# Prompt attention of a hybrid decoder layer: 16-bit products for scores and values, probabilities turned as packed pairs of halves

## The chip, the cores and the metric

The kernel runs on one core of a Trainium2 chip. Its engines are TensorE (PE; the loads of its stationary operand stand apart as PEld), VectorE (DVE), ScalarE (ACT), GpSimd (POOL) and SyncE (SP), which here only issues DMAs. Each engine carries out its own instructions in order and waits on semaphores for the others. The metric is the device time of one execution in microseconds (us); lower is better.

## The reference, cut to what matters

One decoder layer for a prompt of 1024 tokens and for eight short samples. The change touches the attention of the prompt (head group A: eight query heads, two key heads, head size 128, ALiBi, each query keeping its 256 best keys by an indexer) and the projection of its queries:

```python
def dsa_attend(q, qi, wi, q_pos, k, v, ki, k_pos, topk):
    ...
    s = jnp.einsum('btkgd,btskd->btkgs', qg, k_sel) * (HEAD_DIM ** -0.5)
    dist = (q_pos[None, :, None] - sel_pos).astype(f32)
    s = s - slopes[None, None, :, :, None] * dist[:, :, None, None, :]
    s = jnp.where(valid[:, :, None, None, :], s, -jnp.inf)
    p = jax.nn.softmax(s, axis=-1)
    o = jnp.einsum('btkgs,btskd->btkgd', p, v_sel)
    ...
# mixer_layer: mix = concatenate([o_a * silu(gate_a), ...]); y = x + mix @ w_out
```

The kernel doesn't gather: it computes all scores up to the diagonal and adds a very large negative distance where a key was not chosen. All is float32.

## The kernel before, in words

The program is six blocks, one after the other; all engines meet between two of them. Block A normalises, block B projects (45 chunks of 128 columns of the input weight, each as three 16-bit products, line 644, with the indexer and the state-space layer between them), block C does the gated linear unit and the attention into the memory tokens, block D the prompt attention, block E the samples, block F the output projection.

Block B. A chunk's weight is scaled and cut into a 16-bit high part by ACT (lines 772 and 776) and a low part by POOL (line 917) one chunk ahead. Results leave PSUM through ACT (line 784) into `zst` and go to DRAM. The eight chunks of queries are 13, 14, 17, 18, 21, 22, 25 and 26.

Block C transposes keys and values to token order (line 1343), and POOL scales the keys (line 1321). SP loads the queries of the first two tiles.

Block D works on units: unit u is a tile t of 128 queries and one key head g, so 16 units, four query heads each; tile t sees (t + 1) blocks of 128 keys. A head goes through this chain:
- PE: scores of all keys of the tile, float32, in PSUM (line 1587), two PSUM places for two heads;
- DVE: adds slope times distance and writes `lg` (line 1654; two buffers), then the negated row maximum (line 1658);
- ACT: the exponential with row sums into `pr` (line 1623); DVE inverts the sum (line 1637), ACT writes a diagonal matrix with the inverse (line 1611).

Then, for each block of keys k of the unit: "turn" k is four float32 products of the probabilities with the diagonals (line 1561), which transpose and divide at once, into one of two PSUM places; a copy of 128x512 to `prT` follows, on ACT for even and on DVE for odd blocks, counted over the whole stage (line 1604); "value" k is one float32 product of 512 columns, with the values as stationary operand (line 1572). When all are added, DVE multiplies the result into the gate (line 1669).

The order is written out by hand. In step s the heads of unit s go through the first part while the turns and values of unit s - 1 are done. `steps` lists these as turn 0, turn 1, value 0, turn 2, value 1, ... and cuts the list into one piece for each of the four heads j; on every engine the piece of head j stands behind head j's own work:

```python
cut = [len(todo) * j // 4 for j in range(5)]          # PE: scores of head j, then todo[j]
if s and j == 0: pe.wait_ge(p_ready, GQA * s)         # all heads of the unit before are through
exp(hh); diagonal(hh - 1); copies of todo[j]          # ACT, in this order
```

The text writes T3 for turn 3 and V3 for value 3, and counts blocks k from 0 within a unit. SP loads queries two tiles ahead, and then the keys of the first two samples (lines 1692 to 1694). POOL prepares `dist` for the tiles from 2 on (lines 1529 and 1530) and afterwards makes small constants for block E (lines 1539 to 1551).

## Time and profile before

| | |
|---|---|
| median of three runs | 2072.8 us (2068.49 to 2073.71) |
| the profiled execution | 2071.27 us, its span 2069.7 us |
| busy in the span | PE 1858.3 us (90%), DVE 1096.8 (53%), ACT 839.5 (41%), POOL 293.7 (14%) |
| mean granted TensorE clock | 0.956 of 2.4 GHz |
| block D | 1303.5 to 1535.1 us of the span |

A row of a group of instructions reads: line, engine, operation, what it writes <- what it reads, its size, the count | busy us, mean ns of one | idle time of the engine ahead of it and what ended it. A float32 matmul stands in the trace as two records, a transpose and a 16-bit product as one. Records of matmuls overlap (each is modelled to its end), so what one costs in a row of them is the distance from start to start.

### The profile page before, as it was taken

Reading aid. Unit: us, or ns where it says so; the run is one execution under the profiler, and the core shown is the slowest. Engines: PE = TensorE matmul, PEld = TensorE weight load, DVE = VectorE, ACT = ScalarE, POOL = GpSimd, SP = SyncE. Lnnn points to the kernel's source line nnn. Section 1 sums busy time; section 2 is a strip of 40 time slices with the busy share of each in tenths; the row PEclk is TensorE's granted clock in tenths of the full one; section 3 lists DMA queues with packets and bytes.
Section 4 is the critical chain, followed back from the end, with each engine's and each line's share of the span. In section 5 each row is a group of like instructions: output and inputs, shape, how many; then the busy total and the mean of one; then the engine's idle time right before and its main releaser. Section 6 shows DMA issues by size and latency. Waiting matters only on the chain. (4 is left out here: it accounts for less than half of the span.)

```text
span 2069.7 us, 31722 instructions
## 1 busy us (share of the span) xinstructions
PE 1858.3 (90%) x12951; PEld 1267.6 (61%) x12951; DVE 1096.8 (53%) x2047; ACT 839.5 (41%) x1447; POOL 293.7 (14%) x182
## 2 busy tenths in 40 slices
PE   5979999997999999999999797898888459898997
PEld 3555555554666666666666457555455138787886
DVE  5544045558777866867765025665535762221225
ACT  4454467663344334434343004543336153342431
POOL 3012211111112111211121001220013040000000
PEclk9989999998999999999999899999999669999999
DMA  7522211113232222223211452102027021212124
GB/s 274 168 82 62 79 50 63 42 42 90 67 90 70 82 80 78 68 80 86 80 62 55 170 205 63 31 21 56 1 58 264 29 82 63 63 63 63 63 70 182
DMA packets 186952, 175.92 MB, mean 85 GB/s; under 512 B 27382, under 2 KB 168342, under 8 KB 184054
## 3 DMA queue, kind: packets, MB, share of 16 engines
q1 hardware_dynamic: 166742, 133.18, 20.6%
q10 hardware_dynamic: 14496, 22.95, 3.0%
q0 software_dynamic: 5568, 17.72, 2.5%
q8 instruction: 106, 1.74, 0.3%
q14 instruction: 40, 0.33, 0.0%
HBM read 139.65 MB, written 34.17 MB: 84 GB/s over the span
## 5 line engine op out<-in xcount | busy, mean ns | idle before, releaser
L644 PE MATMUL ps<-h,w 128*128 128x352 f16 (+2 forms) x6096 | 948.4, 316 | 6.4 <-POOL w L917 6.1
L644 PEld LDWEIGHTS ps<-h,w 128*128 128x128 f16 (+1 forms) x6096 | 597.4, 99 | 340.4 <-issue 15.3
L2140 PE MATMUL ps<-w_f,m 128*128 128x256 f16 x3072 | 351.0, 278 | 33.1 <-POOL w_f L2079 16.9
L2140 PEld LDWEIGHTS ps<-w_f,m 128*128 128x128 f16 x3072 | 304.5, 100 | 78.0 <-POOL w_f L2079 17.9
L917 POOL TENSOR_TENSOR w<-wb,w 128x2048 f16<-128x2048 f32 (+1 forms) x45 | 186.6, 4147 | 859.1 <-ACT w L776 859.1
L784 ACT ACTIVATE zst<-ps,unit 128x352 f32<-128x352 f32 (+1 forms) x112 | 63.1, 576 | 327.7 <-PE ps L644 303.6
L1116 DVE MAX8 m<-score 128x8 f32<-128x1024 f32 (+2 forms) x192 | 171.6, 894 | 5.7
L2205 DVE SCALAR_TENSOR_TENSOR y_room<-ps,unit_f,x_f 128x256 f32 (+1 forms) x64 | 31.0, 484 | 266.2 <-PE ps L2140 241.8
L1117 DVE MATCH_REPLACE8 score<-m,score 128x1024 f32<-128x1024 f32 (+2 forms) x192 | 168.1, 876 | 0.0
L1108 DVE SCALAR_TENSOR_TENSOR score<-room,wis,score 128x1024 f32<-128x1024 f32 (+5 forms) x90 | 92.3, 1026 | 79.4 <-ACT room L839 74.3
L758 ACT ACTIVATE absolute<-wb 128x512 bf16<-128x512 f32 (+1 forms) x180 | 112.3, 624 | 35.3 <-DMA wb<-in_w_in_dram 25.0
L772 ACT ACTIVATE wb<-wb,unit 128x2048 f32<-128x2048 f32 (+1 forms) x45 | 89.5, 1988 | 69.1 <-DVE unit L931 69.1
L2274 ACT ACTIVATE qi_s<-y_room 128x256 bf16 (+3 forms) x72 | 29.7, 413 | 199.9 <-DVE y_room L2205 196.9
L1623 ACT ACTIVATE pr<-lg,nmx_d 128x128 f32<-128x128 f32 (+7 forms) x64 | 49.5, 774 | 126.6 <-DVE nmx_d L1658 123.9
L839 ACT ACTIVATE room<-ps,qk_unit 128x1024 f32<-128x1024 f32 (+5 forms) x96 | 76.2, 844 | 55.6 <-PE ps L665 55.1
L1572 PE MATMUL ps<-prT,kv_tok 128*128 128x512 f32 x144 | 78.0, 628 | 19.7 <-ACT prT L1604 13.0
L1561 PEld LDWEIGHTS ps<-inv_d,pr 128*128 128x128 f32 x576 | 75.2, 196 | 28.5 <-issue 17.4
L776 ACT ACTIVATE w<-wb 128x2048 f16<-128x2048 f32 (+1 forms) x45 | 85.3, 1896 | 4.3 <-ACT wb L772 0.4
L1561 PE MATMUL ps<-inv_d,pr 128*128 128x128 f32 x576 | 76.9, 280 | 4.6 <-ACT inv_d L1611 4.5
L928 DVE TENSOR_REDUCE unit<-ps 128x1 f32<-128x4 f32 x45 | 7.2, 161 | 136.2 <-PE ps L627 135.7
L1587 PE MATMUL ps<-kT,v_or_q 128*128 128x512 f32 (+3 forms) x192 | 75.0, 505 | 3.1 <-ACT inv_d L1611 1.7
L1334 PE MATMUL ps<-yT,w_glu_sb 128*128 128x512 f32 (+1 forms) x192 | 63.8, 496 | 13.7 <-DMA w_glu_sb<-in_w_glu_dram 13.7
(409 smaller groups left out, 1813.2 us busy)
## 6 DMA issues: line engine op xcount, KB each, us to landing
wb<-in_w_in_dram SPq DMA_DIRECT2D x44, 1024.0 KB, 5.2
z_scratch<-zst ACTq DMA_DIRECT2D x32, 528.0 KB, 2.7
score<-in_w_out_dram SPq DMA_DIRECT2D x8, 2048.0 KB, 11.6
y_room<-z_scratch SPq DMA_DIRECT2D x8, 1056.0 KB, 17.5
w_kv<-in_w_mem_kv_dram POOLq DMA_DIRECT2D x16, 512.0 KB, 4.3
x_in<-in_x_prompt_dram SPq DMA_DIRECT2D x8, 1024.0 KB, 4.9
x_f<-in_x_prompt_dram SPq DMA_DIRECT2D x8, 1024.0 KB, 5.3
out_y_p_dram<-y_room SPq DMA_DIRECT2D x8, 1024.0 KB, 3.9
```

The costliest lines, as they stand in the source:

```text
L644: last = nc.tensor.matmul(ps[0:m, n, 0:w], w16[:, b, pw_, k, 0:m], h16[:, ph, k, t0:t0 + w], start=(k == 0 and i == 0), stop=(k == KT - 1 ...
L758: nc.scalar.activation(absolute[:, :, 0:w], wb[:, b, 4 * k:4 * k + 4, 0:w], ACT.Abs, accum_out=size[:, b, k:k + 1]).then_inc(w_summed, 1)
L772: nc.scalar.activation(src, src, ACT.Copy, scale=unit[:, c % 4, 1:2]).then_inc(act_link, 1)
L776: nc.scalar.activation(high, src, ACT.Copy).then_inc(w_high, 1)
L839: nc.scalar.activation(rel[:, a, 0:(t + 1) * P], src, ACT.Relu, scale=qk_unit[:, 1 + i:2 + i]).then_inc(act_read, 1)
L917: nc.gpsimd.tensor_tensor(w16[:, b, 1, :, 0:w], wb[:, b, :, 0:w], w16[:, b, 0, :, 0:w], ALU.subtract).then_inc(w_split, 1)
L1108: STT(out=sc, in0=r, scalar=wi, in1=sc, op0=ALU.mult, op1=ALU.add).then_inc(acc_done, 1)
L1116: link(nc.vector.max(out=m8[:], in_=sc))
L1117: link(nc.vector.match_replace(out=sc, in_to_replace=m8[:], in_values=sc, imm_value=REPLACED))
L1561: last = nc.tensor.matmul(ps[:, 4 + gk % 2, j * P:(j + 1) * P], pr[:, u % 2, j, k * P:(k + 1) * P], inv_d[:, u % 2, j, :], start=True, sto ...
L1572: nc.tensor.matmul(ps[:, 6 + u % 2, :], v_, prT[:, gk % 2, :, :].rearrange("p j n -> p (j n)"), start=(k == 0), stop=(k == t)).then_inc(o_ ...
L2140: last = nc.tensor.matmul(ps[:, bank(b, t), 0:SLAB], m16[:, mp, k, t * P:(t + 1) * P], w16[:, b, wp, k, :], start=(k == 0 and j == 0), sto ...
```

## The change: what it does

Queries, keys and values of the prompt become pairs of 16-bit numbers (high and low part, in a common unit), and every product of block D three 16-bit products: high by high, high by low, low by high.

- Block B: a chunk of queries leaves PSUM by two copies on ACT, a 16-bit one into `z16` and a float32 one into `q_all`, and POOL subtracts to get the low part behind its work on the next weight; ACT waits for that before it stores. The sample columns are stored apart.
- Block C: DVE computes the units and cuts the keys into `k16`; POOL's scaling of the keys is gone.
- Block D: the values are cut at its start (ACT, then DVE). Scores are three 16-bit products for each 512 keys. `lg` has three buffers; the exponential is written back into `lg`; the bias takes one more small DVE instruction (`nb`). ACT writes the high half of each probability into every second 16-bit place of `p_words` (`high`), POOL the low half into the others. A turn is four transposes of these float32 words; a value is three 16-bit products that read every second 16-bit place of `prT`. The cut of the list is [0, 0, 1/3, 2/3, 1], the wait for the unit before stands at head 1, and DVE copies only one block in four. The sums divide at the end: DVE inverts four sums at once, SP writes them to DRAM and reads them back spread over the partitions, and POOL multiplies (`scale_mix`). `dist` moves into `kv_tok` with two buffers and is prepared between POOL's other work; the key loads of the samples and POOL's constants move to the stage's end.

```diff
 (block B)
+            def evac_q(c, n, sub):
+                ...
+                nc.scalar.activation(z16[:, sub, 0, t0:t0 + w_p], ps[:, n, 0:w_p], ACT.Copy, scale=Z_SHIFT)
+                ...
+                nc.scalar.activation(q_all[:, t0:t0 + w_p], ps[:, n, 0:w_p], ACT.Copy, scale=Z_SHIFT).then_inc(z_evac, 1)
...
+                if c in Q_HEAD:
+                    act.wait_ge(q_split, 3 * (Q_ORDER.index(c) + 1))
+                    act.dma_start(z_dram[c - FIRST_Z, :, SEQ:TOK], zst[:, sub, SEQ:TOK]).then_inc(z_stored[sub], 16)
+                    act.dma_start(q_dram[Q_HEAD[c]], z16[:, sub]).then_inc(z_stored[sub], 16)
...
 (block C, DVE, behind the gated linear unit)
+            for g in range(N_KV):
+                src = kT[:, g, 0:SEQ]
+                link(TSC(k16[:, 0, g, :], src, inv_unit[:, 0:1], None, ALU.mult))
+                nc.vector.scalar_tensor_tensor(out=k16[:, 1, g, :], in0=src, scalar=inv_unit[:, 0:1], in1=k16[:, 0, g, :],
+                                               op0=ALU.mult, op1=ALU.subtract)
...
 (block D)
-            cut = [len(todo) * j // 4 for j in range(5)]
+            cut = [0] + [len(todo) * j // 3 for j in range(4)]
...
+            pool.wait_ge(v_split, 2)
+            for s, (t, g) in enumerate(UNITS):
+                n = (t + 1) * P
+                for j in range(GQA):
+                    hh = GQA * s + j
+                    if g == 0 and j == 3 and t + 1 in IDX_TILES:
+                        prepare(t + 1)
+                    pool.wait_ge(p_high, hh + 1)
+                    nc.gpsimd.tensor_tensor(halves[:, s % 2, j, 0:n, LOW], lg[:, hh % LG, 0:n], halves[:, s % 2, j, 0:n, HIGH],
+                                            ALU.subtract).then_inc(p_ready, 1)
+                    if j == 1 and s >= 2:
+                        scale_mix(s - 2)
+            for u in range(len(UNITS) - 2, len(UNITS)):
+                scale_mix(u)
...
-                    last = nc.tensor.matmul(ps[:, 4 + gk % 2, j * P:(j + 1) * P], pr[:, u % 2, j, k * P:(k + 1) * P],
-                                            inv_d[:, u % 2, j, :], start=True, stop=True)
+                    last = nc.tensor.transpose(ps[:, 4 + gk % 2, j * P:(j + 1) * P], pw[:, u % 2, j, k * P:(k + 1) * P], ident[:])
...
-                v_ = kv_tok[:, k, 256 + g * P:256 + (g + 1) * P]
-                nc.tensor.matmul(ps[:, 6 + u % 2, :], v_, prT[:, gk % 2, :, :].rearrange("p j n -> p (j n)"),
-                                 start=(k == 0), stop=(k == t)).then_inc(o_mm, 1)
+                half = slice(g * P, (g + 1) * P)
+                for i, (vs, part) in enumerate(((0, HIGH), (0, LOW), (1, HIGH))):
+                    last = nc.tensor.matmul(ps[:, 6 + u % 2, :], v16[:, vs, k, half], halvesT[:, gk % 2, :, part],
+                                            start=(k == 0 and i == 0), stop=(k == t and i == 2))
...
-                            last = nc.tensor.matmul(ps[:, 2 * (hh % 2) + x0 // 512, 0:w], q_t[:, t % 2, GQA * g + j, :],
-                                                    kT[:, g, x0:x0 + w], start=True, stop=True)
+                            for i, (qs, ks) in enumerate(((0, 0), (0, 1), (1, 0))):
+                                last = nc.tensor.matmul(ps[:, 2 * (hh % 2) + x0 // 512, 0:w], q16[:, t % 2, qs, GQA * g + j, :],
+                                                        k16[:, ks, g, x0:x0 + w], start=(i == 0), stop=(i == 2))
...
-                    if s and j == 0:
+                    if s and j == 1:
                         pe.wait_ge(p_ready, GQA * s)
...
-                if kind == "turn" and gk % 2 == parity:
+                if kind == "turn" and (gk % 4 == 1) == vector:
...
+            def high(hh):
+                s, j = hh // GQA, hh % GQA
+                n = (UNITS[s][0] + 1) * P
+                act.wait_ge(exp_done, hh + 1)
+                ...
+                nc.scalar.activation(halves[:, s % 2, j, 0:n, HIGH], lg[:, hh % LG, 0:n], ACT.Copy).then_inc(p_high, 1)
+            nc.scalar.activation(v16[:, 0, :, :], kv_tok[:, 0:QT, 256:512], ACT.Copy, scale=inv_unit[:, 1:2]).then_inc(v_split, 1)
...
-                        nc.scalar.activation(pr[:, s % 2, j, 0:n], lg[:, hh % 2, 0:n], ACT.Exp, bias=nmx[:, hh:hh + 1],
+                        nc.scalar.activation(lg[:, hh % LG, 0:n], lg[:, hh % LG, 0:n], ACT.Exp, bias=nb[:, hh:hh + 1], scale=logit_unit[:, GQA * g + j:GQA * g + j + 1],
                                              accum_out=rs[:, hh:hh + 1]).then_inc(exp_done, 1)
-                        if j:
-                            diagonal(hh - 1)
-                    copy_turned(act, nc.scalar.copy, s - 1, todo[j], 0)
+                        if hh:
+                            high(hh - 1)
+                    elif j == 0:
+                        high(HEADS - 1)
+                    copy_turned(act, nc.scalar.copy, s - 1, todo[j], False)
```

What the new cut and the new wait do to PE is seen in step 15 (the scores of the last unit, and the turns and values of unit 14, with eight key blocks). PE before, from the scores of the step's first head to those of its third (L1587 scores, L1561 turns, L1572 values):

```order
L1587 MATMUL ps<-kT,v_or_q 128x512 x2
L1561 MATMUL ps<-inv_d,pr 128x128 x8
L1572 MATMUL ps<-prT,kv_tok 128x512
L1561 MATMUL ps<-inv_d,pr 128x128 x4
L1587 MATMUL ps<-kT,v_or_q 128x512 x2
L1572 MATMUL ps<-prT,kv_tok 128x512
L1561 MATMUL ps<-inv_d,pr 128x128 x4
L1572 MATMUL ps<-prT,kv_tok 128x512
L1561 MATMUL ps<-inv_d,pr 128x128 x4
L1587 MATMUL ps<-kT,v_or_q 128x512 x2
```

PE in the same step of the changed kernel, from the scores of the first two heads to those of the fourth (L1677 scores, L1649 turns, L1660 values):

```order
L1677 MATMUL ps<-k_room,v_or_q 128x512 x12
L1649 MATMUL ps<-ident,p_words 128x128 x8
L1660 MATMUL ps<-prT,v 128x512 x3
L1649 MATMUL ps<-ident,p_words 128x128 x4
L1660 MATMUL ps<-prT,v 128x512 x3
L1677 MATMUL ps<-k_room,v_or_q 128x512 x6
L1649 MATMUL ps<-ident,p_words 128x128 x4
L1660 MATMUL ps<-prT,v 128x512 x3
L1649 MATMUL ps<-ident,p_words 128x128 x4
L1660 MATMUL ps<-prT,v 128x512 x3
L1649 MATMUL ps<-ident,p_words 128x128 x4
L1677 MATMUL ps<-k_room,v_or_q 128x512 x6
```

Before, the first piece is T0 T1 V0 T2 and the second V1 T3 V2 T4; now the first head has none, the second T0 T1 V0 T2 V1, and the third T3 V2 T4 V3 T5. ACT in step 15 before, its four heads (L1623 exponential, L1611 diagonal, L1604 copy):

```order
L1623 ACTIVATE pr,rs_d<-lg,nmx_d 128x1024
L1604 COPY prT<-ps 128x512 x2
L1623 ACTIVATE pr,rs_d<-lg,nmx_d 128x1024
L1611 ACTIVATE inv_d<-ident,rinv_d 128x128
L1604 COPY prT<-ps 128x512
L1623 ACTIVATE pr,rs_d<-lg,nmx_d 128x1024
L1611 ACTIVATE inv_d<-ident,rinv_d 128x128
L1604 COPY prT<-ps 128x512
L1623 ACTIVATE pr,rs_d<-lg,nmx_d 128x1024
L1611 ACTIVATE inv_d<-ident,rinv_d 128x128 x2
```

ACT in step 15 of the changed kernel (L1719 exponential of a head, L1708 `high` of the head before it, L1697 copy):

```order
L1719 ACTIVATE lg,rs_d<-lg,nb_d,logit_unit 128x1024
L1708 ACTIVATE p_words<-lg 128x1024
L1719 ACTIVATE lg,rs_d<-lg,nb_d,logit_unit 128x1024
L1708 ACTIVATE p_words<-lg 128x1024
L1697 COPY prT<-ps 128x512 x2
L1719 ACTIVATE lg,rs_d<-lg,nb_d,logit_unit 128x1024
L1708 ACTIVATE p_words<-lg 128x1024
L1697 COPY prT<-ps 128x512 x2
L1719 ACTIVATE lg,rs_d<-lg,nb_d,logit_unit 128x1024
L1708 ACTIVATE p_words<-lg 128x1024
L1697 COPY prT<-ps 128x512 x2
```

A full-width `high` now stands between each exponential and the copies of the head's piece, and the last head's `high` is behind the exponential of the next step's first head.

## Rows read from the trace of the kernel before

**Rows 1.** Windows of block D, for tiles 0, 5, 6 and 7, then its tail (us from the span's start).

```profile
core 0: us, PE busy (x) PEld busy (x) DVE busy (x) ACT busy (x) POOL busy (x), PEclk, DMA share, GB/s
1303.50:1312.00 8.50, 6.35 (x26) 4.59 (x27) 5.08 (x24) 6.10 (x24) 8.04 (x5) 0.80 0.06 15
...
1388.00:1422.50 34.50, 31.03 (x144) 20.13 (x143) 21.02 (x32) 12.88 (x29) 5.93 (x21) 1.00 0.07 15
1422.50:1470.50 48.00, 39.97 (x163) 24.20 (x162) 23.38 (x32) 14.87 (x32) 0.00 (x0) 0.93 0.17 50
1470.50:1518.50 48.00, 42.22 (x182) 25.99 (x181) 26.22 (x33) 14.69 (x28) 0.00 (x0) 0.96 0.00 1
1518.50:1535.10 16.60, 15.52 (x82) 10.24 (x82) 4.30 (x7) 3.41 (x8) 0.00 (x0) 1.00 0.00 1
```

**Rows 2.** Timeline of step 15: start, duration (us), engine, line, what.

```profile
1493.12 1.88 PE L1587 MATMUL ps<-kT,v_or_q 128*128 128x512 f32 x4
1495.04 1.22 DVE L1654 SCALAR_TENSOR_TENSOR lg<-dist,ps 128x1024 f32<-128x1024 f32 x1 [1.03 <-PE ps L1587]
...
1497.55 1.15 ACT L1623 ACTIVATE pr<-lg,nmx_d 128x1024 f32<-128x1024 f32 x1 [4.19 <-DVE nmx_d L1658]
...
1498.69 0.56 ACT L1604 COPY prT<-ps 128x512 f32<-128x512 f32 x1
...
1499.31 1.65 PE L1572 MATMUL ps<-prT,kv_tok 128*128 128x512 f32 x2 [2.52 <-ACT prT L1604]
...
1508.05 1.88 PE L1587 MATMUL ps<-kT,v_or_q 128*128 128x512 f32 x4
...
1513.27 1.88 PE L1587 MATMUL ps<-kT,v_or_q 128*128 128x512 f32 x4
```

**Rows 3.** Groups of instructions in block D, shapes apart.

```profile
L1604 ACT COPY prT<-ps 128x512 f32<-128x512 f32 x36 | 20.3, 565 | 12.6 <-PE ps L1561 12.6
...
L1654 DVE SCALAR_TENSOR_TENSOR lg<-dist,ps 128x1024 f32<-128x1024 f32 x8 | 9.8, 1221 | 20.0 <-PE ps L1587 20.0
...
L1623 ACT ACTIVATE pr<-lg,nmx_d 128x128 f32<-128x128 f32 x8 | 3.2, 397 | 6.1 <-DVE nmx_d L1658 5.9
L1530 POOL TENSOR_TENSOR dist<-dist,kmq 128x1024 f32<-128x1024 f32 x1 | 2.4, 2357 | 0.1
...
L1654 DVE SCALAR_TENSOR_TENSOR lg<-kmq,ps 128x128 f32<-128x128 f32 x8 | 2.3, 282 | 2.3 <-PE ps L1587 2.3
```

**Rows 4.** The costliest groups of the whole span.

```profile
L644 PE MATMUL ps<-h,w 128*128 128x352 f16 (+2 forms) x6096 | 948.4, 316 | 6.4 <-POOL w L917 6.1
...
L917 POOL TENSOR_TENSOR w<-wb,w 128x2048 f16<-128x2048 f32 (+1 forms) x45 | 186.6, 4147 | 859.1 <-ACT w L776 859.1
...
L776 ACT ACTIVATE w<-wb 128x2048 f16<-128x2048 f32 (+1 forms) x45 | 85.3, 1896 | 4.3 <-ACT wb L772 0.4
```

**Rows 5.** Timeline, transposes of block C.

```profile
1272.10 0.85 PEld L1381 LDWEIGHTS ps<-ident,w_glu_sb 128*128 128x128 f32 x8 [1.26 <-DVE w_glu_sb L1441]
```

**Rows 6.** Windows: a restart in step 15, transposes of block C, two of block E.

```profile
1500.00:1503.00 3.00, 3.00 (x11) 2.28 (x10) 0.00 (x0) 0.30 (x1) 0.00 (x0) 0.50 0.00 0
1243.00:1249.00 6.00, 5.16 (x40) 3.97 (x39) 1.31 (x3) 4.68 (x10) 0.00 (x0) 1.00 0.00 0
...
1660.00:1700.00 40.00, 19.09 (x94) 12.07 (x95) 31.41 (x23) 25.08 (x25) 24.68 (x8) 0.57 0.24 82
```

**Rows 7.** Timeline of POOL: its constants for block E, first and last.

```profile
1390.89 0.18 POOL L1539 IOTA qrow<- 1x32 f32 x1
...
1394.65 0.57 POOL L1551 IOTA dist_e<- 128x516 f32 x1
```

**Rows 8.** Timeline of ACT and POOL around a chunk's end in block B.

```profile
638.39 0.55 ACT L784 ACTIVATE zst<-ps,unit 128x352 f32<-128x352 f32 x1 [6.61 <-PE ps L644]
...
640.11 2.00 ACT L772 ACTIVATE wb<-wb,unit 128x2048 f32<-128x2048 f32 x1 [1.17 <-DVE unit L931]
...
644.19 4.08 POOL L917 TENSOR_TENSOR w<-wb,w 128x2048 f16<-128x2048 f32 x1 [17.41 <-ACT w L776]
```

More of the change, by code:

```diff
@@ L69 @@
 Z_SHIFT = 2.0 ** -12
+LOG_P = 14.0 * float(np.log(2.0))
 def load_chunk(eng, io, wb, w_loaded, c):
@@ L516, in block_b @@
         low_done = sem("low_done")
+        q_split = sem("q_split")
+        Q_HEAD = {c: (col - OFF_Q) // P for c, (col, _) in enumerate(CHUNKS) if OFF_Q <= col < OFF_K}
+        Q_ORDER = list(Q_HEAD)
         acc_done = sem("acc_done")
@@ L547, in stores @@
         def stores(c):
-            return 1 + (c - FIRST_U) // 2
+            return 1 + sum(2 if x in Q_HEAD else 1 for x in range(c - 2, FIRST_U - 1, -2))
         def turn(c):
@@ L827, in evac_z @@
                     evac(c, n, [(zst[:, sub, t0:t0 + w], every, slice(0, w))], ACT.Silu if gate else ACT.Copy)
+            def evac_q(c, n, sub):
+                t0, w = PIECES[n]
+                w_p = min(w, SEQ - t0)
+                if n == 0 and Q_ORDER.index(c):
+                    act.wait_ge(q_split, 3 * Q_ORDER.index(c))
+                act.wait_ge(z_ready, before(c) + (n + 1))
+                nc.scalar.activation(z16[:, sub, 0, t0:t0 + w_p], ps[:, n, 0:w_p], ACT.Copy, scale=Z_SHIFT)
+                if n == 2:
+                    nc.scalar.activation(zst[:, sub, SEQ:TOK], ps[:, n, w - NS:w], ACT.Copy, scale=unit[:, c % 4, 2:3])
+                nc.scalar.activation(q_all[:, t0:t0 + w_p], ps[:, n, 0:w_p], ACT.Copy, scale=Z_SHIFT).then_inc(z_evac, 1)
             def relu_pair(c, i):
@@ L917, in _ @@
                 nc.gpsimd.tensor_tensor(w16[:, b, 1, :, 0:w], wb[:, b, :, 0:w], w16[:, b, 0, :, 0:w], ALU.subtract).then_inc(w_split, 1)
+                if c - 1 in Q_HEAD:
+                    for n in range(3):
+                        t0, w = PIECES[n]
+                        mine = slice(t0, min(t0 + w, SEQ))
+                        pool.wait_ge(z_evac, before(c - 1) + (n + 1))
+                        nc.gpsimd.tensor_tensor(z16[:, (c - 1 - FIRST_U) % 2, 1, mine], q_all[:, mine], z16[:, (c - 1 - FIRST_U) % 2, 0, mine],
+                                                ALU.subtract).then_inc(q_split, 1)
         @block.vector
@@ L1316, in _ @@
                                          pattern=[[-1, SEQ]], channel_multiplier=1))
-            pool.wait_ge(kv_turned, QT + 1)
-            for g in range(N_KV):
-                link(nc.gpsimd.tensor_scalar(kT[:, g, 0:SEQ], kT[:, g, 0:SEQ], SCALE, None, ALU.mult))
         @block.tensor
@@ L1479, in block_d @@
+        q16 = v["q16"]
+        v16 = sb("v16", [P, 2, QT, N_KV * HEAD_DIM], F16)
+        LG = 3
+        lg = sb("lg", [P, LG, SEQ])
+        pw = sb("p_words", [P, 2, GQA, SEQ])
+        prT = sb("prT", [P, 2, GQA * P])
+        halves = pw[:].rearrange("p b j n -> p (b j n)").bitcast(F16).rearrange("p (b j n s) -> p b j n s", b=2, j=GQA, s=2)
+        halvesT = prT[:].rearrange("p b n -> p (b n)").bitcast(F16).rearrange("p (b n s) -> p b n s", b=2, s=2)
+        LOW, HIGH = 0, 1
         HEADS = QT * N_HEADS
```

173 lines of the change are left out of this document (108 added, 65 removed).

## The prediction, made before the changed kernel had run

> **What bounds the kernel now.** The page's busy shares come first: PE is busy for 90% of the span, so a part of the program matters by what PE does or waits for in it. The windows of block D show it busy for most of every tile [rows 1]: 40.0 of 48 us in tile 6, 42.2 of 48 in tile 7, 31.0 of 34.5 in tile 5, with ACT and DVE at a third to a half. The stage is 231.6 us long, 1303.5 to 1535.1.
>
> The timeline of step 15 says what the waits are [rows 2]. Its first head is a chain through all engines: scores at 1493.12, DVE's add at 1495.04, exponential at 1497.55, ACT's copy of turn 0 at 1498.69, V0 at 1499.31, so 6.2 us until PE goes on, and PE had been idle for 2.5. The third and fourth heads are 5.22 us apart (1508.05 to 1513.27). That is pure PE work: two float32 score products and two values at 0.86 each (four records of 512 columns in 1.88 us with the last one's drain, 1.72 without [rows 2]), which leaves 0.89 for each of two turns. There every value's copy was made in the piece before, so nothing that stands behind this head's exponential is needed. The whole step takes 25.3 us (1493.1 to 1518.4). The same counting gives 6.2 for the chain, 1.7 for V0 and T2 and 3 x 5.22, 23.6 us; the rest is a half clock behind the gap (below). So PE work and the chain of the first head set block D.
>
> **PE's work in block D falls.** A 16-bit product of 352 columns costs 948.4 us / 6096 = 0.156 us [rows 4]; 512 columns are 0.22. Three make 0.65 in place of 0.86 for a value and for 512 columns of scores. Four transposes cost 0.43 (0.85 for eight [rows 5]) in place of 0.89 for a turn. A key block of turn and value goes from 1.75 to 1.10 us, 72 of them: 47 us less. Scores: 72 x 512 columns, 15 us less. If PE stayed the bound, that would be the gain. It doesn't.
>
> **The chain of a head grows.** By rows 3, with n from 128 to 1024 and a line between: DVE's add and its maximum are 0.28 to 1.22 us each, the exponential 0.40 to 1.15. The small `nb` instruction has no row here; I take 0.2 with its handover (0.1 to 0.4, the ends from the shortest rows of DVE, the add of 128 columns at 0.28 above all). `high` isn't in the trace: ACT's nearest are the copy of 512 at 0.565 [rows 3] and the 16-bit cast of 2048 at 1.90 [rows 4], so 1.0 at 1024 (0.9 to 1.15). `low` on POOL: 2.1 (half of 4.15 for 2048 [rows 4]) to 2.36 [rows 3]; I take 2.2 at 1024.
>
> Step 15, counted from E, the end of PE's last value of the step before, without clock effects:
> - Heads 0 and 1. Scores 1.28, handover 0.2, add and maximum 2.5, `nb` 0.2: exponential at E + 4.2, done at 5.35. Only then comes `high` of the last head of the unit before (6.45), then its `low` on POOL (8.7), and all turns wait for it. T0 at 8.75, its copy ends at 10.05, V0 at 10.75, T2 11.2, V1 11.85. Before, heads 0 and 1 took 9.3 + 5.2 = 14.5 us, so here 2.7 are won.
> - Head 2, piece T3 V2 T4 V3 T5: V3 needs the copy of T3, which stands on ACT behind this head's exponential and `high`. By rows 2 that is 6.2 us for exponential and copy, less 0.44 for the shorter scores, plus 0.2 and 1.0 to 1.1: 7.05. V3 and T5: 8.15.
> - Head 3, piece V4 T6 V5 T7 V6 V7: V6 needs the copy of T6 in the same way: 7.05 + 2 x 0.65 = 8.35. Before, heads 2 and 3 took 10.4 us together; now 16.5.
>
> Sum 28.35 us against 25.3 before. The same walk, with each tile's widths, its pieces, and who copies which block (DVE one in four, whose copy stands behind the maximum alone), gives for step 14 27.2, 13 23.3, 12 19.6, 11 19.0, 10 17.4, 9 16.7, 8 15.3, 7 13.55, 6 11.15, 5 9.55, 4 9.1, 3 7.55, 2 6.9, 1 5.5, 0 3.2. For tiles: tile 7 55.6 (before 48), tile 6 42.9 (48), tile 5 36.4 (34.5), tiles 4 to 1 89.8 (76), tile 0 8.7 (8.5): 233.4 against 215. In narrow tiles fixed parts of the chain (handovers, `nb`, two ACT passes, POOL) weigh most; in tile 6 the old cut was itself unlucky, so little is lost there.
>
> **Start and tail of block D.** The values' high part is an ACT pass of 2048 elements, 1.9 [rows 4], and the low part a DVE pass at 1.05 ns an element [rows 3], 2.3, both ahead of DVE's first add: +4.3 us. Tail: `high` 1.1 and `low` 2.2, then eight blocks at 1.10 with 0.8 for the first copy, DVE 0.9, and then, new at the end, POOL's multiplication of 512 columns (1.3) and the constants, 1390.9 to 1395.2, 4.3 us [rows 7]: 19.5 against 16.6. The SP traffic (sums out and back, queries, the samples' keys, some 14 us of issue) has a whole unit of 28 us to hide under; if it had not, it would cost up to 14.
>
> Block D without clock effects: 4.3 + 233.4 + 19.5 = 257, +25.7 us against 231.6.
>
> **The clock.** After an idle time of 2.5 us PE ran at granted 0.50, 1.2 GHz, from 1500 to 1503 [rows 6]: about 3.9 us at half speed, 1.95 us lost. In the changed stage PE is idle that long two or three times a step: 6.2 us ahead of T0, 4.2 and 3.6 us ahead of V3 and V6 in step 15. I count 24 such gaps; 12 in the wide tiles at 1.9, and 12 in the narrow ones, where only 1 us or so of PE work follows on the chain, at 0.9: +34 us. Bounds: nothing if the gaps are judged short, and 77 if the clock never rises (68 us of PE work on the chain and 9 in the tail, doubled).
>
> The clock needs one thing weighed. Transposes become half of the turn work, and in the trace before, a stretch of almost only transposes (36 of 40 instructions, 5.2 of 6 us busy) kept granted 1.00 [rows 6]. The Trainium skill ("TensorE: Matmul & The Clock Gate", Part 4) says that transpose mode doesn't count as busy in the same way for the clock. By the row the transposes don't lower it; by the page the changed stage would be near the half-clock rival below.
>
> **Blocks B and C.** A chunk of queries costs ACT three more passes of about 0.5 and a wait for POOL's last 320 columns (0.7). Between a chunk's last copy and the next split ACT idles for 1.17 us anyway [rows 8], and the weight's low part is ready at 648.3, and the next chunk is 144 products of 0.156 us away, at about 661: 12 us of cover, 0 cost (up to 1 us each for 8 chunks if that were wrong). The keys' cut is 4.6 us of DVE while PE and ACT turn keys and values; 0. POOL's scaling was hidden too: 0.
>
> **Strided halves.** Values read every second 16-bit place. No row shows it; bounds are 0.65 us a value and twice that. I take 0.65, the rate of rows 4, and keep 1.3 as a rival. The Trainium skill ("SBUF — State Buffer", on cachelines) lets a step of two 16-bit elements run free, which by itself would leave the sum as it is.
>
> **Sum.** Made against the profiled execution: 2071.3 + 25.7 + 34 = 2131 us. The median of the runs is 1.5 above the profiled one: 2132.
>
> **Rivals.**
> 1. The chain is covered (faster). If the copies were made in time in heads 2 and 3, each of these would take only ACT's 3.6 us at full width, and only the wait ahead of T0 would stay. Its 16 waits sum to 110 us, ACT's pieces to 71, start and tail 24: 205, 27 less, 2046. For it: PE work falls by 62 us and three `lg` buffers let DVE run ahead. Against: ACT carries out its list in order, and the copy of T3 stands behind this head's exponential.
> 2. Half clock for all of block D. If every gap comes before the clock has risen, the stage is 257 + 77: 2175. For it: a stretch of block E with PE busy 19 of 40 us was granted 0.57 [rows 6]. Against: the bursts in step 15 are over 4 us.
> 3. Strided values at half rate: 0.65 more for some 38 values on the chain, +25: 2157.
> 4. The change does its work and both sides cancel (no clock loss, chain some 20 us shorter than counted): 2065 to 2079.
>
> **How the numbers follow.** Forecast (chain plus a partly halved clock, 2132, its own range 2100 to 2165) 0.68; rival 1 0.10; rival 2 0.09; rival 3 0.08; rival 4 0.05. Half of rival 4 is within 0.3% (6 us, about what a measurement here can tell from no change), most of the rest slower: faster 0.11, same 0.04, slower 0.85. The range leaves out rival 1, rival 4 and little above: 2092 to 2176.
>
> **What would show it.** Right: block D about 290 us long; step 15 about 28 us or more, with PE's idle time ahead of L1649 ended by POOL's L1616, and ahead of L1660 by ACT's copies L1697; granted clock in it 0.6 to 0.8; PE busy under 60%. Small constants of POOL right ahead of block E. Blocks A, B, C, E and F unchanged within 3 us. Wrong: PE's bound kept with short waits (block D under 230 us), a copy that doesn't wait for `high`, or time lost in block B by PE waiting for POOL's low part of a weight.

## The result and the profile after

The changed kernel takes 2138.5 us (median of 4 runs, 2132.3 to 2140.0) against 2072.4 for the kernel before in the same job: 1.0316 times as long, 95% interval 1.0292 to 1.0341. The forecast was 2132, so slower by about as much as was worked out; but two errors of opposite sign stand in that sum.

The page of the profiled execution (span 2138.3 us), its busy times and the granted clock in 40 slices:

```profile
PE 1833.8 (86%) x12831; PEld 1238.3 (58%) x12831; DVE 1114.4 (52%) x2078; ACT 892.9 (42%) x1498; POOL 423.0 (20%) x284
...
PE   4979999997999999999998885566567638999997
...
PEclk9989999998999999999999997888768858999999
```

The weak slices lie in block D, 1307.6 to 1617.5 us. Windows of it, cut as in [rows 1] (tile 0 with the start of the stage, tiles 5, 6, 7, and the tail; us, busy us and count of each engine, granted clock, DMA share, GB/s):

```profile
core 0: us, PE busy (x) PEld busy (x) DVE busy (x) ACT busy (x) POOL busy (x), PEclk, DMA share, GB/s
1307.60:1322.50 14.90, 5.40 (x31) 3.07 (x32) 8.85 (x26) 8.70 (x25) 3.21 (x7) 0.56 0.04 7
1433.00:1476.20 43.20, 26.10 (x126) 15.20 (x125) 20.92 (x31) 20.43 (x32) 22.39 (x13) 0.84 0.14 25
1476.20:1528.40 52.20, 33.82 (x141) 18.02 (x140) 23.05 (x31) 23.60 (x34) 26.06 (x13) 0.77 0.11 21
1528.40:1596.40 68.00, 40.78 (x154) 20.16 (x152) 25.88 (x32) 26.90 (x36) 21.05 (x10) 0.73 0.15 43
1596.40:1617.50 21.10, 11.28 (x57) 7.02 (x56) 2.97 (x5) 3.74 (x7) 8.89 (x24) 0.74 0.05 13
```

Tile 7 went from 48.0 us with PE busy for 42.2 to 68.0 with 40.8; no other engine is busy for half of it. The timeline of step 15 shows the holes (start, duration, and in brackets the idle time ahead with what ended it):

```profile
1561.95 4.49 PE L1677 MATMUL ps<-k_room,v_or_q 128*128 128x512 f16 x12
...
1567.57 1.24 ACT L1719 ACTIVATE lg<-lg,nb_d,logit_unit 128x1024 f32<-128x1024 f32 x1 [7.73 <-DVE nb_d L1758]
...
1568.81 1.32 ACT L1708 ACTIVATE p_words<-lg 128x1024 f16<-128x1024 f32 x1
...
1570.20 2.36 POOL L1616 TENSOR_TENSOR p_words<-lg,p_words 128x1024 f16<-128x1024 f32 x1 [8.85 <-ACT p_words L1708]
...
1572.62 1.97 PE L1649 MATMUL ps<-ident,p_words 128*128 128x128 f32 x8 [6.19 <-POOL p_words L1616]
...
1574.41 1.43 PE L1660 MATMUL ps<-prT,v 128*128 128x512 f16 x3
...
1576.80 1.46 PE L1677 MATMUL ps<-k_room,v_or_q 128*128 128x512 f16 x6
...
1581.11 1.24 ACT L1719 ACTIVATE lg<-lg,nb_d,logit_unit 128x1024 f32<-128x1024 f32 x1 [4.21 <-DVE nb_d L1758]
...
1582.35 1.32 ACT L1708 ACTIVATE p_words<-lg 128x1024 f16<-128x1024 f32 x1
...
1583.54 1.03 ACT L1697 COPY prT<-ps 128x512 f32<-128x512 f32 x2
...
1584.15 1.46 PE L1660 MATMUL ps<-prT,v 128*128 128x512 f16 x3 [4.34 <-ACT prT L1697]
...
1586.26 2.77 PE L1677 MATMUL ps<-k_room,v_or_q 128*128 128x512 f16 x6
...
1594.92 1.66 PE L1660 MATMUL ps<-prT,v 128*128 128x512 f16 x6 [3.46 <-ACT prT L1697]
```

Read it against [rows 2]. There the third and fourth heads followed each other at PE's own pace, 5.22 us. Here PE goes idle three times a step: 6.19 us until POOL has the last low half, and 4.34 and 3.46 until a copy is made that stands on ACT behind an exponential and a `high`. So three marks of the forecast are there: a step well over 28 us, PE's idle time ahead of L1649 ended by L1616, and ahead of L1660 by L1697. Groups of block D, shapes apart, that answer to [rows 3] (count | busy us, mean ns | idle time ahead, what ended it):

```profile
L1649 PE MATMUL ps<-ident,p_words 128*128 128x128 f32 x288 | 56.7, 343 | 72.1 <-POOL p_words L1616 72.1
...
L1660 PE MATMUL ps<-prT,v 128*128 128x512 f16 x216 | 74.1, 463 | 39.2 <-ACT prT L1697 37.1
...
L1616 POOL TENSOR_TENSOR p_words<-lg,p_words 128x1024 f16<-128x1024 f32 x8 | 18.8, 2358 | 38.8 <-ACT p_words L1708 38.8
...
L1758 DVE TENSOR_SCALAR nb_d<-nmx_d,logit_unit 128x1 f32<-128x1 f32 x64 | 13.7, 214 | 2.3
...
L1708 ACT ACTIVATE p_words<-lg 128x1024 f16<-128x1024 f32 x8 | 10.6, 1329 | 0.0
L1753 DVE SCALAR_TENSOR_TENSOR lg<-kv_tok,slope_d,ps 128x1024 f32<-128x1024 f32 x8 | 10.2, 1278 | 18.2 <-PE ps L1677 18.2
...
L1719 ACT ACTIVATE lg<-lg,nb_d,logit_unit 128x1024 f32<-128x1024 f32 x8 | 9.9, 1240 | 37.9 <-DVE nb_d L1758 37.8
```

`high` takes 1.33 us where 1.0 was taken (bounds 0.9 to 1.15), the exponential 1.24 where it was 1.15, DVE's add 1.28 where it was 1.22, `low` 2.36 where 2.2 was taken.

The spans differ by 68.6 us. Stage by stage (after less before, rounded): block D +78.3 (309.9 against 231.6), the end of block B and block C +4.1, from there to block F's first large product +4.1, and from that to the end -17.8 (381.2 against 399.0). The last was not foreseen at all. Block F has the same code in both kernels: a loop of three rounds, two slabs of columns in each, and two more slabs behind it. In the trace of before PE stands still where the loop jumps back to its start. This is the first jump:

```profile
1775.95 1.49 PE L2130 MATMUL ps<-w_f,m 128*32 128x256 f16 x48
1780.51 0.80 PE L2140 MATMUL ps<-w_f,m 128*128 128x256 f16 x3 [3.07 <-DVE y_room L2190]
1783.85 16.39 PE L2140 MATMUL ps<-w_f,m 128*128 128x256 f16 x137 [2.54 <-issue]
```

"issue" is a wait for nothing that the profile shows. For the first halt it names DVE's adds (L2190), but after the change PE starts the same product at 1863.68, before those adds have begun (1864.35). The same pair comes at the second jump, at 1875.30 (3.26) and 1879.72 (3.62). After the change PE has no idle time at these places. In the kernel before, the DMA engines move almost nothing around the first halt (first window); behind the second one, and behind that of the second jump, they are full and the clock is at its lower level:

```profile
1776.00:1780.00 4.00, 1.44 (x49) 1.15 (x48) 3.73 (x7) 2.75 (x5) 0.00 (x0) 0.96 0.01 4
...
1783.80:1787.00 3.20, 3.15 (x18) 2.33 (x18) 0.00 (x0) 0.00 (x0) 0.00 (x0) 0.58 1.10 343
1879.70:1883.00 3.30, 3.28 (x16) 2.29 (x16) 0.00 (x0) 0.00 (x0) 0.00 (x0) 0.50 1.09 348
```

The page counts what the instruction queue fetched, first for before, then for after:

```profile
q8 instruction: 106, 1.74, 0.3%
```

```profile
q8 instruction: 87, 1.43, 0.3%
```

The difference lies at the loop. In 160 us around the two jumps, 1740 to 1900 before and 1830 to 1990 after, the same count is:

```profile
q8 instruction: 16, 0.26, 0.7%
```

```profile
q8 instruction: 2, 0.03, 0.1%
```

### The profile page after: what moved, and what is told of

Its sections match the earlier page's. It is cut to its first block and busy times, and to the rows that moved or that the text cites. A ratio compares the mean times of both kernels' runs of the same rounds, so it can differ in the third digit from the quotient of the medians.

```text
span 2138.3 us, 31729 instructions
## 1 busy us (share of the span) xinstructions
PE 1833.8 (86%) x12831; PEld 1238.3 (58%) x12831; DVE 1114.4 (52%) x2078; ACT 892.9 (42%) x1498; POOL 423.0 (20%) x284
## 5 line engine op out<-in xcount | busy, mean ns | idle before, releaser
L2239 PE MATMUL ps<-w_f,m 128*128 128x256 f16 x3072 | 345.8, 276 | 20.7 <-POOL w_f L2178 16.7
L2239 PEld LDWEIGHTS ps<-w_f,m 128*128 128x128 f16 x3072 | 302.0, 99 | 62.7 <-POOL w_f L2178 17.8
L797 ACT ACTIVATE zst<-ps,unit 128x352 f32<-128x352 f32 (+1 forms) x88 | 49.9, 583 | 255.3 <-PE ps L657 230.6
L1616 POOL TENSOR_TENSOR p_words<-lg,p_words 128x128 f16<-128x128 f32 (+7 forms) x64 | 90.0, 1410 | 289.1 <-ACT p_words L1708 288.9
L1649 PE MATMUL ps<-ident,p_words 128*128 128x128 f32 x288 | 56.7, 343 | 72.1 <-POOL p_words L1616 72.1
L1719 ACT ACTIVATE lg<-lg,nb_d,logit_unit 128x128 f32<-128x128 f32 (+7 forms) x64 | 55.5, 867 | 126.9 <-DVE nb_d L1758 126.2
L1660 PE MATMUL ps<-prT,v 128*128 128x512 f16 x216 | 74.1, 463 | 39.2 <-ACT prT L1697 37.1
L1649 PEld LDWEIGHTS ps<-ident,p_words 128*128 128x128 f32 x288 | 46.0, 180 | 88.8 <-POOL p_words L1616 77.8
L1677 PE MATMUL ps<-k_room,v_or_q 128*128 128x512 f16 (+3 forms) x288 | 73.1, 404 | 11.5 <-DVE lg L1753 6.0
L1753 DVE SCALAR_TENSOR_TENSOR lg<-kv_tok,slope_d,ps 128x384 f32<-128x384 f32 (+5 forms) x48 | 45.4, 945 | 65.9 <-PE ps L1677 64.5
## 6 DMA issues: line engine op xcount, KB each, us to landing
score<-in_w_out_dram SPq DMA_DIRECT2D x8, 2048.0 KB, 10.6
```

What stands on the lines that cost most here:

```text
L1616: nc.gpsimd.tensor_tensor(halves[:, s % 2, j, 0:n, LOW], lg[:, hh % LG, 0:n], halves[:, s % 2, j, 0:n, HIGH], ALU.subtract).then_inc(p_rea ...
L1649: last = nc.tensor.transpose(ps[:, 4 + gk % 2, j * P:(j + 1) * P], pw[:, u % 2, j, k * P:(k + 1) * P], ident[:])
L2239: last = nc.tensor.matmul(ps[:, bank(b, t), 0:SLAB], m16[:, mp, k, t * P:(t + 1) * P], w16[:, b, wp, k, :], start=(k == 0 and j == 0), sto ...
```

## The experiments

All are told by one table. D is from the first scores to block E's first product, E from there to block F's first large product, F from there to the end of the span, all from the profiled execution. The ratio is to the kernel before on the same chip.

```
run                        median   ratio  95% interval      D      E      F
before                     2072.4   1                      231.6  135.5  399.0
after                      2138.5   1.0316 1.0292-1.0341   309.9  139.6  381.2
e1_high_first              2096.3   1.0103 1.0081-1.0126   265.4  139.7  381.2
e2_cut_in_four             2174.8   1.0482 1.0456-1.0508   343.6  140.9  381.0
e3_both                    2101.1   1.0127 1.0105-1.0150   272.6  139.7  381.2
e4_kept_busy               2137.6   1.0303 1.0280-1.0326   296.2  135.8  393.8
e5_pass_in_before          2090.0   1.0075 1.0052-1.0098   248.2  139.1  398.4
e6_no_high                 2086.9   1.0070 1.0052-1.0088   261.0  137.0  379.9
e7_copies_first            2069.5   0.9989 0.9973-1.0004   241.0  139.0  380.1
e8_and_constants           2062.3   0.9944 0.9920-0.9967   237.0  137.6  381.3
e9_scores_ahead            2054.1   0.9909 0.9873-0.9945   224.6  141.0  381.2
e10_copies_before_high     2052.7   0.9905 0.9875-0.9935   224.1  140.7  381.1
f1_before_plus             2053.8   0.9908 0.9873-0.9943   231.7  142.8  381.2
f2_after_plus              2161.6   1.0431 1.0391-1.0470   311.7  143.7  395.8
```

E wanders between 135.5 and 143.7 us with the same code, so small differences between totals say little; D and F are read by themselves.

**The order of ACT's list (e1_high_first).** My theory is that the change costs time by what stands behind what; the rival is that an engine's own work, or the clock, sets the stage.

```diff
+                        if hh:
+                            high(hh - 1)
                         act.wait_ge(nb_ready, hh + 1)
...
-                        if hh:
-                            high(hh - 1)
```

> Changed kernel, but ACT makes the high halves of a head (high, 1.33 us at 1024 columns) ahead of the next head's exponential, while it waits for nb, and no more behind it. Theory (order of ACT's list: everything in a piece stands behind exponential plus high): T0's wait for POOL's low part shortens by nearly one exponential and one high (about 2.5 us at full width), V3 and V6 of step 15 by 1.3 each, so step 15 takes 29 to 30 us in place of 34.4; block D 265 to 280 us in place of 310, the whole 2095 to 2110. Rival (PE's granted clock or an engine's own work sets the stage): the same waits come elsewhere and block D falls by under 10 us, the whole 2128 or more.

Measured: block D 265.4, 44.5 us less, with the very same instructions; the whole 2096.3. Its groups in block D:

```profile
L1660 PE MATMUL ps<-prT,v 128*128 128x512 f16 x216 | 71.2, 448 | 52.4 <-ACT prT L1697 40.8 <-DVE prT L1697 11.5
...
L1649 PE MATMUL ps<-ident,p_words 128*128 128x128 f32 x288 | 51.7, 320 | 33.6 <-POOL p_words L1616 33.6
```

The wait for POOL's low half fell from 72.1 to 33.6 us. Step 15 took 28.8 us (1522.16 to the end of V7 at 1550.9) in place of 34.4. The theory stands. But part of the wait only moved: that ahead of the values, for copies, grew from 39.2 to 52.4 us, since the first copy of a step still stands behind an exponential. And 15.7 us of the gain are PE's busy time (165.2 us against 180.9), at a granted clock of 0.82 in place of 0.77.

**The old cut (e2_cut_in_four, e3_both).**

```diff
-            cut = [0] + [len(todo) * j // 3 for j in range(4)]
+            cut = [len(todo) * j // 4 for j in range(5)]
...
-                    if s and j == 1:
+                    if s and j == 0:
                         pe.wait_ge(p_ready, GQA * s)
```

> Changed kernel, but a unit's turns and values are cut over four heads as before the change, not over heads 1 to 3. Theory (chain): head 0 of a step now also waits for POOL's low part of the unit before, but every later head carries fewer dependent pieces: 26 to 28 us counted for step 15 without clock against 28.35, so block D within 295 to 312 us and the whole 2122 to 2142. Rival (the cut into three was what the low part's delay needs): PE waits at head 0 for exponential, high and low, 8.7 us, and then each later head still waits once: block D over 325 us, the whole over 2150.

> Changed kernel with both: high ahead of the next exponential, and the cut over four heads. Theory (chain): with high early the low part is ready 4 to 5 us after a step's start, so head 0 can carry turns: step 15 about 26 to 27 us, block D 250 to 270 us, the whole 2080 to 2100, a little below the one with high ahead alone. Rival (cut of three is needed in any case): slower than the one with high ahead alone by 10 us or more.

The first missed: 343.6 us, which was the rival's case. PE's wait ahead of L1649 for POOL grew from 72.1 to 94.1, that for ACT's copies from 37.1 to 44.1. With the low half 10.7 us late in a step, whatever head 0 carries waits with it. With `high` early the old cut costs 7.2 us in block D (272.6 against 265.4) where I expected a gain of some us. PE's wait for the low half is 53.4 us there against 33.6, its wait for copies 39.2 against 52.4: even an early `high` leaves the low half too late for turns in head 0, and that costs more than the shorter pieces give back. The cut over three heads was a sound answer to the late low half, and it is not where the time went.

**The clock (e4_kept_busy).**

```diff
+                        fill(ps[:, 4 + gk % 2, :], 5 * (UNITS[s - 1][0] + 1) // 2)
                         pe.wait_ge(p_ready, GQA * s)
...
+                            pe.wait_ge(s_read, GQA * s + j)
+                            fill(ps[:, 2 * ((j + 1) % 2), :], 3 * (UNITS[s - 1][0] + 1) // 2)
                         (turn if kind == "turn" else value)(s - 1, k)
```

> Changed kernel with products added on PE that nothing reads: 20 of 512 columns in tile 7 (fewer in narrower tiles) while PE waits for the low part ahead of T0, and 12 while it waits for the late copy in heads 2 and 3. Theory (a part of the loss is the clock that falls in PE's idle times, counted as 34 us): granted clock in block D near 1.00, block D 15 to 45 us shorter than 310, the whole 2095 to 2125. Rival (the clock loss is off the chain): granted clock up but block D within 8 us, or longer where the added products end later than what PE waited for.

The total is that of the changed kernel (2137.6; expected were 2095 to 2125), and by it alone one would say that the clock costs nothing. The stages say otherwise: block D is 13.7 us shorter, though PE carries out 284 products more, 66.8 us of them, and block F is 12.6 longer (393.8), for the reason that f1 and f2 show below. One row over block D, of the kernel before, of the changed one and then of this one:

```profile
1303.50:1535.10 231.60, 204.16 (x912) 129.06 (x912) 133.96 (x244) 92.04 (x228) 28.51 (x31) 0.97 0.09 25
```

```profile
1307.60:1617.50 309.90, 180.91 (x792) 98.45 (x792) 139.54 (x243) 137.92 (x247) 141.65 (x112) 0.77 0.15 32
```

```profile
1307.50:1603.70 296.20, 218.38 (x1076) 115.26 (x1077) 139.54 (x243) 137.83 (x247) 142.01 (x112) 0.89 0.16 34
```

So the fallen clock costs at least 13.7 us here. It was raised only to 0.89, and some added products end later than what PE waited for; how much more it costs stays open. The 15 to 45 us expected off block D were just missed.

**The pass by itself (e5_pass_in_before, e6_no_high).** One adds such a pass to the kernel before, the other takes it out of the changed one. In the second the exponential writes the high half itself, and low halves are computed from other numbers.

```diff
+                nc.scalar.activation(spare16[:, 0:n], pr[:, s % 2, j, 0:n], ACT.Copy).then_inc(passed, 1)
...
                                              accum_out=rs[:, hh:hh + 1]).then_inc(exp_done, 1)
+                        if hh:
+                            extra(hh - 1)
```

```diff
-                        nc.scalar.activation(lg[:, hh % LG, 0:n], lg[:, hh % LG, 0:n], ACT.Exp, bias=nb[:, hh:hh + 1], scale=logit_unit[:, GQA * g + j:GQA * g + j + 1],
+                        nc.scalar.activation(halves[:, s % 2, j, 0:n, HIGH], lg[:, hh % LG, 0:n], ACT.Exp, bias=nb[:, hh:hh + 1], scale=logit_unit[:, GQA * g + j:GQA * g + j + 1],
...
-                        if hh:
-                            high(hh - 1)
```

> Kernel before, with one more full-width ACT pass for each head of block D (the head before's probabilities cast to 16 bits side by side, into a place that nothing reads), put where the changed kernel has high: behind the exponential, ahead of the copies. Theory (every copy that PE waits for stands behind it): before the change one value a step waits for such a copy, so each step grows by about one pass, 0.3 to 1.1 us by width, 10 to 16 us over block D, and block D 242 to 250 us long in place of 231.6. Rival (ACT, busy for 41% of the span, takes it in its idle time): block D within 3 us of before.

> Changed kernel without the high pass: the exponential writes the 16-bit half itself, and POOL's low subtracts it from another float32 row of the same size, so that low takes as long (its values are not the low halves; this leaves out the correct low part). Theory (the pass costs by where it stands, not by its own time): like the one with high ahead of the exponential, which took 44 us off block D, and a little more since low starts 1.3 us earlier: block D 250 to 265 us. Rival (ACT's own work is the bound, 8 x 1.3 us a pair of steps): far below that one, block D under 240 us.

In both, block D came out in the expected range. In before the pass costs 16.6 us in block D (248.2), though ACT was idle for most of the stage. Left out of the changed kernel, it gives 48.9 us (261.0), hardly more than moving it (44.5). So it is its place that costs. The casts themselves, side by side in e5, and then the exponential of e6, which writes every second place:

```profile
L1616 ACT ACTIVATE spare<-pr 128x1024 f16<-128x1024 f32 x7 | 7.3, 1040 | 0.0
```

```profile
L1721 ACT ACTIVATE p_words<-lg,nb_d,logit_unit 128x1024 f16<-128x1024 f32 x8 | 12.2, 1524 | 37.7 <-DVE nb_d L1756 37.7
```

A cast of 1024 side by side takes 1.04 us, into every second place 1.33; the exponential 1.24 into float32 side by side, 1.52 into every second 16-bit place. My 1.0 was right for a cast, and wrong for a strided one.

**What is left of the waits (e7_copies_first, e8_and_constants).** Copies stand ahead of the exponential in heads 1 to 3; then POOL's constants go to the start of block D.

```diff
                         if hh:
                             high(hh - 1)
+                        if j >= 1:
+                            copy_turned(act, nc.scalar.copy, s - 1, todo[j], False)
                         act.wait_ge(nb_ready, hh + 1)
...
-                    copy_turned(act, nc.scalar.copy, s - 1, todo[j], False)
+                    if s == len(UNITS) or j == 0:
+                        copy_turned(act, nc.scalar.copy, s - 1, todo[j], False)
```

> High ahead of the exponential as in the run before, and in heads 1 to 3 ACT's copies of turned blocks too stand ahead of this head's exponential, not behind it. Theory (what is left of the wait is DVE's add, maximum and nb and the exponential, 4 us, behind which the copy stands though it needs nothing of them): V3 and V6 wait for the copy's own 0.6 us, a head falls to what ACT has to do in it (exponential 1.24, high 1.33, one or two copies 0.57: 3.7 us at full width), step 15 to 17 to 20 us; block D 200 to 235 us, the whole 2035 to 2070, below the kernel before. Rival (exponentials then come late instead, since each copy waits for PE): block D within 10 us of 265, the whole over 2085.

> As the run with the copies ahead of the exponential, and POOL makes its constants for block E at the start of block D, while DVE and ACT cut the values, not at its end. Theory (the 4.3 us of constants are on the path into block E): 3.5 to 5 us less than the run before it. Rival (block E's start waits for POOL's last multiplication and the samples' keys as well): under 1.5 us less.

The waits for copies fell from 52.4 to 18.3 us, block D by 24.4 to 241.0: in the right direction and 6 us short of my range. The wait for POOL grew again, from 33.6 to 45.8: exponential, `high` and `low` of a unit's last head take what they took, and the shorter step leaves less work ahead of T0 to cover them. That is read from the two traces; no run tested it. The constants gave 4.0 us in block D (237.0), as expected. The whole is 2062.3, 0.9944 of before; that is 7.2 less than in e7, more than the constants explain, and the profiled executions differ by 3.6.

**Scores one head ahead (e9_scores_ahead, e10_copies_before_high).**

```diff
-            for s in range(len(UNITS) + 1):
-                todo = steps(s - 1) if s else [[]] * 4
-                for j in range(GQA):
+            def scores(hh):
...
+            scores(0)
+            for s in range(len(UNITS) + 1):
+                todo = steps(s - 1) if s else [[]] * 4
+                for j in range(GQA):
+                    scores(GQA * s + j + 1)
```

> As the run with the constants early, and PE issues each head's scores one head ahead of its place, before the turns and values of the piece before. Theory (in that run's trace of step 15 DVE's add still waits 4 to 5 us for scores that stand on PE behind V0 and V1, which wait for T0's copy; with the scores ahead DVE and ACT run on through this wait): a step is set by ACT's work, some 3.6 us a head at full width, so 15 to 16 us; block D 205 to 225 us in place of about 239, the whole 2030 to 2050. Rival (POOL's low of the last head is what each step waits for, and starts no earlier): block D within 8 us of 239.

> As the run with the scores ahead, and in head 1 ACT's copy of the first turned blocks stands ahead of the high halves of head 0 too. Theory (T0's copy is what PE waits for in head 1, and high of head 0 is needed by nobody so soon): up to 1.3 us less a step at full width, 5 to 12 us over block D. Rival (T0 itself is late, since POOL's low of the unit's last head is; ACT would then wait for PE in head 1 and high comes later): no change or up to 10 us more.

Block D of e9 is 224.6 us, at the upper end of what was expected; the whole, 2054.1, missed its 2030 to 2050. ACT's own work was to set a step at 15 to 16 us and does not: from one T0 to the next tile 7 takes 17.7 (1480.80 to 1498.46). The further move of e10 brought nothing (224.1), which was the rival's case. The window and groups of block D in e9:

```profile
1305.30:1529.90 224.60, 155.58 (x794) 86.44 (x794) 136.22 (x243) 141.44 (x247) 143.73 (x112) 0.86 0.21 44
```

```profile
L1661 PE MATMUL ps<-prT,v 128*128 128x512 f16 x216 | 64.4, 412 | 11.9 <-DVE prT L1702 5.8 <-ACT prT L1702 5.6
...
L1676 PE MATMUL ps<-k_room,v_or_q 128*128 128x512 f16 (+3 forms) x288 | 63.0, 351 | 20.7 <-DVE lg L1761 18.6
...
L1650 PE MATMUL ps<-ident,p_words 128*128 128x128 f32 x288 | 50.7, 315 | 34.8 <-POOL p_words L1634 34.8
```

Four changes of order took 85 us off block D (309.9 to 224.6) and left every product, pass and copy as it was. Of what remains the wait for POOL's low half is the largest, 34.8 us. The next is new: scores a head ahead wait for DVE to have read the PSUM place that they take, 20.7 us in all against 8.4 in e8. No run tried either.

**The place of the loop (f1_before_plus, f2_after_plus).** Is the gain in block F the change's work?

```diff
             pe.wait_ge(ident_ready, 1)
+            for _ in range(16):          # f1, in the kernel before; 120 in f2, in the changed kernel
+                nc.tensor.transpose(ps[:, 7, 0:P], ident[:], ident[:])
```

> Kernel before with 16 transposes added on PE at the start of block A, where it waits for the first rows; nothing reads them. They move all later PE instructions by 32 places. Theory (the 18 us won in block F are fetching of PE's instructions at the loop's end, which depends on where the loop stands): by so small a move the waits at the two loop ends, 5.6 and 6.9 us in the trace of before, stay within some us, block F 390 to 400 us from its first product in place of 399. Rival (the stalls belong to data, not to code): exactly 399 and the same two waits.

> Changed kernel with 120 transposes added on PE at the start of block A, where it waits for the first rows; nothing reads them. PE then has the count of products of the kernel before (12951), and its loop in block F stands where it stood there. Theory (code position): the waits at the loop's two ends are back, 5 to 7 us each, and block F takes 394 to 400 us from its first product in place of 381; the whole 2145 to 2160. Rival (the gain of 18 us comes from what block D or E does otherwise, for instance what they leave in memory or queues): block F stays at 381 us, the whole at 2138 plus at most 5 in block A.

With 120 transposes of no use at its start, so that PE has 12951 products as in before, the changed kernel gets both halts back:

```profile
1875.26 1.01 PE L2241 MATMUL ps<-w_f,m 128*128 128x256 f16 x4 [3.02 <-DVE y_room L2291]
1877.77 22.32 PE L2241 MATMUL ps<-w_f,m 128*128 128x256 f16 x188 [1.50 <-issue]
1969.14 0.60 PE L2241 MATMUL ps<-w_f,m 128*128 128x256 f16 x4 [2.94 <-DVE y_room L2291]
1972.13 22.91 PE L2241 MATMUL ps<-w_f,m 128*128 128x256 f16 x188 [2.39 <-issue]
```

Block F takes 395.8 us, as the theory said, and block D starts 2.7 us later. The whole, 2161.6, is just over the expected 2145 to 2160. With 16 transposes the kernel before loses both halts: block F 381.2, the whole 2053.8, 0.9908 of before. Here both my numbers missed: I had expected a small move to change little, and it changed all. Over all runs F is 379.9 to 381.3 where PE has 12831 or 12967 products, and 393.8 to 399.0 with 12951 or 13115. The instruction queue goes with it: 87 or 88 packets in the first kind (f1: 88), 106 or 107 in the second (f2: 106, e4: 107). That the place of PE's code decides is shown. That PE waits there for its own instructions is what the packets and the "issue" waits suggest. Loads that fill the DMA engines can lengthen the second halt of a pair, but not the first, in which they are nearly idle; no run varied the load, so why the place matters stays open.

## Why the prediction came out right, and where it was not

**What bounds block D: right.** The forecast was that 62 us less PE work would give nothing and the chain of a head would bind. e1 shows the part of it that rests on ACT's list, e7 and e9 the waits for copies and for scores. POOL's own part was read from the traces only.

**The steps of the chain: right in place, short in size.** In step 15 heads 0 and 1 took 14.85 us (counted 11.85), head 2 9.46 (8.15), head 3 10.14 to the next step (8.35): 34.4 against 28.35 without the clock. Less the 4.3 us of the start, the eight tiles took 10.6, 18.5, 23.2, 30.4, 38.5, 43.2, 52.2 and 68.0 us, 284.5 in all, 51 more than the 233.4 counted. The term that was mis-sized is `high`: 1.33 for 1.0, outside its bounds of 0.9 to 1.15. With the exponential, the add and `low` (0.09, 0.06, 0.16 more at 1024) that makes 1.6 us a step at full width (0.64 for heads 0 and 1, 0.48 each for heads 2 and 3), some 20 us over 16 steps if narrower ones take 1.2. This is an estimate from the rows; no run gave it apart.

**The clock: right in kind, its size within bounds.** By subtraction that leaves 31 us of the 51 to the clock, where 34 were put, at 24 gaps. e4 shows at least 13.7. A bound from the other side is PE's busy time in block D: it fell by 23.3 us (204.16 to 180.91) where 62 us less work had been counted, so slower products, on the chain or off it, can have added 39 at most. Granted 0.73 to 0.84 in the wide tiles was foreseen as 0.6 to 0.8. Transposes being half of the turn work did not bring the half clock of rival 2. The 120 transposes at the start of f2 bear on this too, since PE does nothing else from 12.9 to 28.2 us:

```profile
12.80:14.80 2.00, 1.93 (x9) 1.93 (x10) 0.62 (x1) 0.00 (x0) 1.33 (x12) 1.00 1.03 330
...
22.00:28.30 6.30, 6.30 (x60) 6.30 (x59) 3.73 (x4) 0.20 (x1) 0.00 (x0) 1.00 0.85 284
```

The clock column shows 1.00 in both, but the pace does not: one transpose in 0.22 us at first, and one in 0.105 later, as in [rows 5]. Full pace followed on nothing but transposes, so the row by which transposes don't lower the clock [rows 6] was the right one to go by here.

**Start, tail and the other blocks.** First add at 1311.93, 4.3 us behind the first scores; tail 21.1 (19.5 expected), the constants right ahead of block E, and 4 us back when they are moved. Blocks B and C were put at 0 and took 4.1 more, 2.1 of them in block C, where PE's first product waits 14.8 us for a load in place of 13.7; no run looked into it.

**Strided halves: right for the values, wrong for who writes them.** Three products of 512 columns take 0.84 us with the last one's drain, and a block in the tail follows the next after 1.115 us (1.10 expected). From start to start the three take 0.69 us, against 0.65 for three score products, which read side by side, so reading every second place costs PE next to nothing; rival 3 is out. Writing every second place cost ACT 0.3 us a pass at 1024, which I had not looked for.

**Rival 1 did not come, and other orders went most of the way to it.** It was given 205 us of block D with covered copies; e9 reached 224.6. No order reached 205.

**Block F: not foreseen, -17.8.** "Unchanged within 3 us" is the sentence that failed. (The 4.1 us more of block E and of what stands ahead of block D break it too.) Block D came 19 us over the forecast (309.9 against 291) and block F as much under, so 2138 next to 2132 is partly luck. With the loop where it stood before (f2), the change costs 4.3%, not 3.2%.

**The best version.** e9 and e10 beat both kernels, 0.9909 and 0.9905. But f1, which is the kernel before with its loop moved, is as fast (0.9908). In the profiled executions block D of e9 is 7.1 us shorter than that of f1 (224.6 against 231.7) and starts 3.0 later (1305.3 against 1302.3); in the medians nothing of it is left. That the change is worth its while even in its best order is not shown.

## What to carry to other kernels

Before adding a pass to an engine that is idle for half of a stage, look at what stands behind it in that engine's list: here the same instructions took 309.9 us in one order and 224.6 in another. Put what another engine waits for (copies, high halves) ahead of what itself has to wait (the exponential), and issue the next scores before the products that wait. Compare versions stage by stage: a total hid a gain of 14 us in one run and made a luckily placed loop look like a gain of 18 in another.

## What the runs showed of the hardware

- Sixteen instructions of no use, far ahead of a loop, changed the time of its block by 18 us of 399 (f1 against before): 12.5 us of halts at its two jumps back went away, and with them the stretches behind at a granted clock of 0.50 to 0.58.
- ACT writes 16-bit results into every second place more slowly than side by side (1.33 in the changed kernel against 1.04 us in e5, for 1024); PE reads them at nearly full rate (0.69 against 0.65 us for three products of 512).
- An exponential of 1024 with a scale taken from a tensor took 1.24 us, without one 1.15; DVE's add with its scalar from a tensor 1.28, with a constant 1.22. These are the changed kernel and the one before, which also differ in the places read and written; no run changed the scalar alone.
- On PE 120 transposes with nothing between them went from one in 0.22 us to one in 0.105 (f2).
